# The last five weight units of each expert turn fetched through ScalarE's transfer queue

## The chip, the cores and the metric

The kernel runs on one core of one Trainium2 chip. The time is the device time of one execution, in microseconds (us); three runs of the kernel before gave a median of 2097.55 us (2097.33 to 2103.76). The core's engines are TensorE (PE), VectorE (DVE), ScalarE (ACT), GpSimd (POOL) and SyncE (SP). SP computes nothing here: it waits on semaphores and issues transfers.

## The reference, cut to what matters

One token block of 256 rows by 1024 columns goes through a first block (mLSTM and differential attention, then a mixture of 32 experts) and a second one (two layers with feed-forward, state space, retention and windowed attention). Only the mixture of experts matters here:

```python
gates = one_hot of the two chosen experts of each token, times their weights
for e in range(N_EXPERTS):                         # 32
    hid = jax.nn.silu(t @ w_eg[e]) * (t @ w_eu[e])   # 1024 x 512 each
    out = out + gates[:, e:e + 1] * (hid @ w_ed[e])  # 512 x 1024
```

All float32: 32 experts hold 201 MB of weights, and each weight is used once for at most a few tokens.

## The kernel before

**Turns and units.** The experts are worked off four at a time: a turn. With up to 32 tokens for each expert all tokens fit in one pass, and there are 8 turns, counted 0 to 7 here. The number is read from memory at run time, so each engine runs a hardware loop. The weights of a turn are 24 units of 128 x 2048 floats (1 MB): units 0 to 7 are the gate projection, 8 to 15 the up projection, 16 to 23 the down projection. TensorE multiplies each with four matmuls, one for each expert, 512 columns wide (L1452 for gate and up, L1484 for down; the profile shows each as two, so a unit is x8 in its rows and a pair x16) and counts the semaphore `used` up by one. I write 5(i) for unit 5 of turn i.

**Slots.** Nineteen slots hold units. Units 0 to 18 have a slot each (`slot_of`). Units 19 to 23 go into slots 2 to 6, when TensorE has read units 2 to 6 of the same turn; and units 2 to 6 of the next turn go there again when TensorE has read 19 to 23. The other slots are free for the next turn once its unit of this turn has been read. `read_out` gives the value of `used` from which a load may start. Neighbours are fetched in one transfer of 2 MB where they lie together: (0, 1) to (14, 15), (19, 20) and (21, 22); 16, 17, 18 and 23 go singly. A pair has one landing semaphore.

**Who fetches.** In `moe_loads` SP first fills the slots with units 0 to 18 of turn 0, during the attention stage. It then fetches 19 to 23 of turn 0, and in a loop over turns 1 to 7 all loads in the order of their numbers, each behind its own wait on `used`. An engine's instructions run in their order, so a load that must wait holds up those behind it. After the loop SP goes on to the units of the second block (L521), which use slots 0 to 5 again.

**What lies between gate/up and down.** After unit 15 TensorE turns the selection, gathers the tokens of the next turn (32 matmuls, L1422), waits for DVE's product `hid`, turns it (L1466), waits for ScalarE's copy, and then takes units 16 to 23, with four matmuls that sum rows into tokens (L1477) behind unit 21 and again behind 23. ScalarE has four steps in a turn (`moe_scalar`): Silu of the gate bank, two copies of turned tiles, and two copies of the down banks.

```python
def read_by(u):

    if u >= EXPERT_SLOTS:
        return LOADS + slot_of(u) + 1
    return (u + EXPERT_SLOTS - SHARED_FROM if u in range(SHARED_FROM, SHARED_FROM + LOADS - EXPERT_SLOTS) else u) + 1
```

Of the kernel before, what the change touches and what calls it, by code (L numbers as in the profile page):

```python
# [13 lines left out]
UNIT = 2048  # L14
# [13 lines left out]
QUADS = EXPERTS // QUAD  # L28
# [1252 lines left out]
EXPERT_SLOTS = 19  # L1281
# [6 lines left out]
EXPERT_LOADS = sorted(TOGETHER + [(16,), (17,), (18,), (23,)])  # L1288
BLOCKS = TOGETHER + [(16, 17), (18, 23)]
# [3 lines left out]
def slot_of(u):  # L1293

    return u if u < EXPERT_SLOTS else u - EXPERT_SLOTS + SHARED_FROM
# [7 lines left out]
def landing(u):  # L1303

    slot = slot_of(u)
    return slot - slot % 2 if slot < 16 else slot
# [9 lines left out]
# [7 lines that stand above are left out]
def read_out(turn, units):  # L1323

    return turn * LOADS + max(read_by(u) for u in units)
# [19 lines left out]
def since(n):  # L1345
    return n + 1
# [6 lines left out]
def raise_ahead(engine, M, name):  # L1353
    for n in AHEAD[name]:
        engine.sem_inc(M[n], 1)
# [39 lines left out]
                             bc(m.gcols[:, 4 * g:4 * g + 4], [P, 4, P]), ALU.mult)  # L1395


def moe_scalar(act, m, ps, M):
    raise_ahead(act, M, "scalar")
    turns = act.value_load(m.r.turns_i[0:1, 0:1], min_val=QUADS, max_val=QUADS * PASSES)  # L1400
    with act.Fori(0, turns) as i:
        act.wait_ge(M["used"], (i + 1) * LOADS + UP_UNIT)
        act.wait_ge(M["hidden"], since(i))
        act.activation(m.eg, ps[GATE][:], ACT.Silu).then_inc(M["gate_silu"], 1)
        act.wait_ge(M["turned"], since(i + 1))
        act.wait_ge(M["summed"], since(i * 4))
        act.activation(m.selgT, ps[TURN][:, 0:T], ACT.Copy).then_inc(M["selgT"], 1)
        act.wait_ge(M["hid_turned"], since(i + 1))
        act.activation(m.hidT, ps[TURN][:], ACT.Copy).then_inc(M["hidT"], 1)
        for n in range(2):  # L1410
            act.wait_ge(M["used"], (i + 1) * LOADS + DOWN_UNIT + 4 * (n + 1))
            act.activation(m.ym[:, n * 512:(n + 1) * 512], ps[DOWN + n][:], ACT.Copy).then_inc(M["rows"], 1)
    return turns
# [75 lines left out]
        sums(1)  # L1489


def moe_loads(sp, m, B, U, F, M, landed, experts):


    sp.sem_inc(M["used"], LOADS)

    def load(u, quad):
        block = [u in units for units in BLOCKS].index(True)
        at = BLOCKS[block].index(u) * UNIT
        sp.dma_start(m.expert_slots[slot_of(u)], experts[quad, block, :, at:at + UNIT]).then_inc(landed[landing(u)], 16)  # L1500

    def load_when_read(turn, units, quad):

        sp.wait_ge(M["used"], read_out(turn, units))
        if len(units) == 1:
            load(units[0], quad)
        else:
            sp.dma_start(m.expert_pairs[slot_of(units[0]) // 2], experts[quad, BLOCKS.index(units)]).then_inc(
                landed[landing(units[0])], 16)

    sp.wait_ge(*B.filled("ds1.1.1"))
    sp.wait_ge(*B.filled("ms.3"))
    for u in (6, 7, 8):
        load(u, 0)
    sp.wait_ge(*B.filled("daT.2"))
    for u in (9, 10):
        load(u, 0)
    sp.wait_ge(*B.filled("vdtok.1"))
    load(11, 0)


    def load_after(unit):
        sp.wait_ge(*U.given_back(unit))
        load(U.slot(unit), 0)

    load_after("z.0")
    sp.wait_ge(*F.at("d_var"))
    load(13, 0)
    load_after("z.1")
    sp.wait_ge(*B.filled("hT.1"))  # L1530
    load(14, 0)
    sp.wait_ge(*F.at("ym", 2))
    load(12, 0)
    sp.wait_ge(*B.filled("ydT.1"))
    load(15, 0)
    sp.wait_ge(*F.at("y_lo", 3))
    load(16, 0)
    for unit in OUT_SPLIT:
        load_after(unit)
        if unit == "out.1.0":  # L1540
            load(18, 0)
    sp.wait_ge(*B.filled("route"))
    load(17, 0)
    for units in EXPERT_LOADS:
        if units[0] >= EXPERT_SLOTS:
            load_when_read(0, units, 0)
    sp.wait_ge(*F.at("passes"))
    turns = sp.value_load(m.r.turns_i[0:1, 0:1], min_val=QUADS, max_val=QUADS * PASSES)
    with sp.Fori(1, turns) as i:
        quad = i % QUADS  # L1550
        for units in EXPERT_LOADS:
            load_when_read(i, units, bass.ds(quad, 1))
    return turns


# [20 lines left out]
def unit_hi(act, m, U, F, names, j, his):  # L1576

    if j >= len(his):
        act.wait_ge(*U.given_back(names[j - len(his)]))
    act.wait_ge(*U.landed(names[j]))  # L1580
    act.activation(his[j % len(his)], m.ring[U.slot(names[j])], ACT.Copy).then_inc(F["unit_hi"], 1)  # L1581
# [69 lines left out]
def ffn_split_names(f):  # L1651
    return ffn_unit_names(f)[WHOLE_UNITS:]
# [1327 lines left out]
def build(nc, x, const, first, second, layer, post, post2, normf, w_first, w_experts, w_layers, out):  # L2980
    with ExitStack() as ctx:
# [3 lines left out]
        def sem(name):  # L2985
            return ctx.enter_context(nc.semaphore(name))

        @contextmanager
        def both(dt):

            with ExitStack() as own:
                yield lambda name, n: own.enter_context(nc.sbuf_tensor(name, [P, n], dt))[:]

        m = lay_out(sb, both)
        ps = [ctx.enter_context(nc.psum_tensor(f"bank{b}", [P, 512], F32)) for b in range(BANKS)]
        full = [sem(f"bank{b}_full") for b in range(BANKS)]
        free = [sem(f"bank{b}_read") for b in range(BANKS)]
        landed = [sem(f"slot{s}_landed") for s in range(SLOTS)]
# [5 lines left out]
        M = {n: sem(f"moe_{n}") for n in ("sel", "selg", "gathered", "columns", "used", "gate_silu", "dve_step", "hidden",  # L3004
                                          "turned", "selgT", "hid_turned", "hidT", "rows", "summed", "added")}
# [6 lines left out]
        experts_landed = [sem(f"expert_slot{u}_landed") for u in range(EXPERT_SLOTS)]  # L3012

        def layer_parts(l):
            B = Banks(full, free, LAYER_JOBS, B1.after(), l)
            U = Units(landed, parts, LAYER_UNITS, LAYER_SLOTS, *U1.after(), B, l)
            G = Flags(lambda n: flags[n] if n in flags else flags.setdefault(n, sem(n)), "b_", LAYER_PER, l, LAYER_BEFORE)
            return B, U, G
# [7 lines left out]
        block = ctx.enter_context(nc.Block())  # L3026
# [67 lines left out]
        @block.scalar  # L3094
        def _(act):
            first = Chain(act, steps["act"])
            first_scalar(act, first, m, ps, B1, U1, F)
            act.wait_ge(*F.at("passes"))
            turns = moe_scalar(act, m, ps, M)
            for t in range(TT):  # L3100
                act.wait_ge(M["added"], turns * 4 + 2 + t)
                act.activation(m.spare[t], m.x[:, t, :], ACT.Square, scale=D ** -0.5,
                               accum_out=m.ss[:, t:t + 1]).then_inc(first_layer["f2.pss"], 1)
                act.wait_ge(*first_layer.at("f2.pss", t + 1))
                act.wait_ge(gained, t + 1)
                act.activation(m.spare[t], m.xn[:, t, :], ACT.Square, scale=D ** -0.5,
                               accum_out=m.pr[:, t:t + 1]).then_inc(first_layer["f2.ss"], 1)
            layers = [layer_parts(l) for l in range(LAYERS)]

            def first_columns(l):  # L3110

                B, U, G = layers[l]
                act.wait_ge(layer_loads, l * 16 + 16)
                ffn_columns_scalar(act, m, ps, B, G, "f1", m.lp["gpre1"], 0)

            def first_unit(l):
                B, U, G = layers[l]
                unit_hi(act, m, U, G, ffn_split_names("f1"), 0, m.whi_r)

            first_columns(0)  # L3120
            first_unit(0)
            for l in range(LAYERS):
                B, U, G = layers[l]
                step = Chain(act, steps["act"], first.n, ACT_STEPS, l)
                ffn_scalar(act, step, m, ps, B, U, G, "f1", m.lp["gpre1"], lambda j: mix_unit_scalar(act, m, U, G, j),
                           lambda t: mix_columns_scalar(act, m, ps, B, G, t))
                mix_scalar(act, step, m, ps, B, U, G,
                           lambda j: unit_hi(act, m, U, G, ffn_split_names("f2"), j, m.whi_r),
                           lambda t: ffn_columns_scalar(act, m, ps, B, G, "f2", m.lp["gpre2"], t))
                more = l + 1 < LAYERS  # L3130
                ffn_scalar(act, step, m, ps, B, U, G, "f2", m.lp["gpre2"], (lambda j: first_unit(l + 1)) if more else None,
                           (lambda t: first_columns(l + 1)) if more else None)
                assert step.n == ACT_STEPS, step.n
            for _, _, G in layers:
                close(G)
# [229 lines left out]
```

## Time and profile before

| What | Value |
|---|---|
| Median of 3 runs | 2097.55 us |
| The profiled execution's own time | 2095.58 us |
| Its span in the profile | 2093.8 us |
| PE busy | 1921.5 us (92% of the span) |
| Turn 0 to 7 of the experts on TensorE | 161.8 to 601.8 us |
| Moved by all transfers | 486.05 MB |

The span is 1.8 us shorter than the device time. Shares over the whole span hide the stages: the second block keeps TensorE full and leaves the transfers time to spare, the experts do the reverse. So the rows to read are those of the experts' stage, by slices and by single turns.

### The profile page before, as it was taken

To read this page: it belongs to the slowest core of one execution; us is meant where nothing else is said; L and a number is where in the kernel's file an instruction comes from. 1 tells how busy PE (TensorE), PEld (TensorE's weight loads), DVE (VectorE), ACT (ScalarE), POOL (GpSimd) and SP (SyncE) were. 2 spreads that over 40 slices of the span, in tenths; PEclk is the share of its full clock that TensorE was granted. 3 is DMA by queue.
4 is the path that set the end of the run, shared out by engine and by line. 5 is a ranking of instruction groups with operands and counts; after the bars stand their busy time and mean duration, and the time that the engine had idled before them with its cause. 6 is when DMAs were issued, how large, how long until landed. Compare 5 with 4: busy or idle time off the path is not lost. (4 is left out here: it accounts for less than half of the span.)

```text
span 2093.8 us, 29838 instructions
## 1 busy us (share of the span) xinstructions
PE 1921.5 (92%) x12410; PEld 1553.7 (74%) x12410; DVE 1147.3 (55%) x1587; ACT 884.6 (42%) x1290; POOL 47.1 (2%) x103
## 2 busy tenths in 40 slices
PE   7998676666689999999999999999999999999998
PEld 7983222121158887999999988888878999998887
DVE  6762110010147656468865676476664779656763
ACT  5531000000035444468653554354444677535542
POOL 0010000000010000000000000000000000000000
PEclk9999888888899999999999999999999999999999
DMA  7488999999994554543444655455545434455552
GB/s 284 173 310 332 427 427 426 426 428 426 428 393 146 226 197 173 189 142 121 172 149 154 224 190 193 161 181 202 200 165 198 162 121 152 143 180 204 184 199 80
DMA packets 56532, 486.05 MB, mean 232 GB/s; under 512 B 6272, under 2 KB 6272, under 8 KB 7392
## 3 DMA queue, kind: packets, MB, share of 16 engines
q1 hardware_dynamic: 55264, 476.24, 59.5%
q0 software_dynamic: 1152, 8.16, 1.0%
q8 instruction: 85, 1.39, 0.3%
q14 instruction: 31, 0.25, 0.0%
HBM read 483.33 MB, written 1.05 MB: 231 GB/s over the span
## 5 line engine op out<-in xcount | busy, mean ns | idle before, releaser
L1588 DVE TENSOR_TENSOR ring_parts<-ring,work_parts 128x2048 fp32r<-128x2048 f32 x178 | 407.4, 2291 | 204.1 <-ACT work_parts L1581 160.7
L1581 ACT ACTIVATE work_parts<-ring 128x2048 fp32r<-128x2048 f32 x128 | 244.5, 1912 | 142.0 <-PE bank L1711 80.3
L1610 PE MATMUL bank<-work_parts 128*128 128x256 f32 x1184 | 276.7, 283 | 0.8 <-DVE ring_parts L1588 0.8
L1610 PE MATMUL bank<-rows_parts,ring_parts 128*128 128x256 f32 x864 | 244.4, 283 | 0.0
L1610 PE MATMUL bank<-rows_parts,work_parts 128*128 128x256 f32 x800 | 227.8, 285 | 0.0
L1625 PE MATMUL bank<-work_parts 128*128 128x512 f32 x840 | 213.2, 393 | 0.0
L1610 PEld LDWEIGHTS bank<-work_parts 128*128 128x128 f32 x1184 | 206.6, 192 | 1.3 <-issue 1.1
L1623 PEld LDWEIGHTS bank<-work_parts,ring_parts 128*128 128x128 f32 x1280 | 174.6, 190 | 12.3
L1623 PE MATMUL bank<-work_parts,ring_parts 128*128 128x256 f32 x1280 | 178.5, 282 | 0.0
L1452 PE MATMUL bank<-work 128*32 128x512 f32 x640 | 108.3, 814 | 73.0 <-DMA work<-in_w_experts 73.0
L1625 PEld LDWEIGHTS bank<-work_parts 128*128 128x128 f32 x840 | 150.1, 189 | 26.2
L1610 PEld LDWEIGHTS bank<-rows_parts,ring_parts 128*128 128x128 f32 x864 | 165.8, 192 | 0.0
L1711 PE MATMUL bank<-work_parts 128*128 128x512 f32 x512 | 161.5, 389 | 0.0
L1588 DVE TENSOR_TENSOR ring_parts<-ring,columns_parts 128x2048 fp32r<-128x2048 f32 x56 | 128.2, 2290 | 56.5 <-ACT columns_parts L1581 25.2
L1610 PEld LDWEIGHTS bank<-rows_parts,work_parts 128*128 128x128 f32 x800 | 153.8, 192 | 3.1 <-issue 3.0
L1452 PEld LDWEIGHTS bank<-work 128*32 128x32 f32 x640 | 20.6, 129 | 159.8 <-DMA work<-in_w_experts 120.9
L1378 DVE TENSOR_TENSOR work<-work,bank 128x512 f32<-128x512 f32 x8 | 5.5, 690 | 241.8 <-PE bank L1452 241.8
L1711 PE MATMUL bank<-ring_parts,work_parts 128*128 128x512 f32 x352 | 136.9, 389 | 0.0
L1711 PEld LDWEIGHTS bank<-work_parts 128*128 128x128 f32 x512 | 96.1, 188 | 20.1
L1610 PE MATMUL bank<-work_parts,ring_parts 128*128 128x256 f32 x384 | 108.7, 283 | 0.0
L1610 PE MATMUL bank<-work_parts,columns_parts 128*128 128x256 f32 x448 | 107.2, 283 | 0.0
L1945 PE MATMUL bank<-work_parts 128*128 128x512 f32 x288 | 105.3, 389 | 0.0
(402 smaller groups left out, 3303.5 us busy)
## 6 DMA issues: line engine op xcount, KB each, us to landing
ring<-in_w_layers SPq DMA_DIRECT2D x242, 1024.0 KB, 4.8
ring<-in_w_experts SPq DMA_DIRECT2D x37, 2048.0 KB, 38.1
work<-in_w_experts SPq DMA_DIRECT2D x35, 2048.0 KB, 24.0
work<-in_w_experts SPq DMA_DIRECT2D x34, 1024.0 KB, 34.4
ring<-in_w_first SPq DMA_DIRECT2D x16, 1024.0 KB, 4.9
columns<-in_w_experts SPq DMA_DIRECT2D x8, 1024.0 KB, 36.3
ring<-in_w_experts SPq DMA_DIRECT2D x6, 1024.0 KB, 7.7
work<-in_post POOLq DMA_DIRECT2D x3, 1024.0 KB, 5.2
```

The costliest lines, as they stand in the source:

```text
L1378: dve.tensor_tensor(m.hid, m.eg, ps[UP][:], ALU.mult).then_inc(M["hidden"], 1)
L1452: mm = pe.matmul(ps[bank][rows_of(e), :], m.hc[:, k, rows_of(e)], w[:, e, :], start=k == 0, stop=k == KT - 1)
L1581: act.activation(his[j % len(his)], m.ring[U.slot(names[j])], ACT.Copy).then_inc(F["unit_hi"], 1)
L1588: dve.tensor_tensor(m.ring_r[slot], m.ring[slot], his[j % len(his)].bitcast(F32), ALU.subtract).then_inc(F["unit_lo"], 1)
L1610: mm = pe.matmul(out, w, x, start=k + n == 0, stop=k == KT - 1 and n == 2)
L1623: pe.matmul(bank[:, 0:T], lo[:, k, :], both[:, k, 0:T], start=False, stop=False)
L1625: mm = pe.matmul(bank[:], hi[:, k, :], both[:, k, :], start=False, stop=k == KT - 1)
L1711: mm = pe.matmul(ps[B.bank(job)][:], x, w, start=kk + q == 0, stop=kk == FT - 1 and q == 2)
L1945: mm = pe.matmul(ps[B.bank(job)][:], x, w, start=kk + n == 0, stop=kk == KT - 1 and n == 2)
```

## The change

SP no longer fetches units 19 to 23. In turn i ScalarE fetches them at the head of its own loop body, by the same three transfers, (19, 20), (21, 22) and 23, each behind the same wait as before. The bytes, the slots, the sizes and the waits of all loads stay. Loads issued by ScalarE go into another queue than those issued by SP.

```diff
-def moe_scalar(act, m, ps, M):
+def moe_scalar(act, m, ps, M, landed, experts):
     raise_ahead(act, M, "scalar")
     turns = act.value_load(m.r.turns_i[0:1, 0:1], min_val=QUADS, max_val=QUADS * PASSES)
     with act.Fori(0, turns) as i:
+        quad = i % QUADS
+        for units in EXPERT_LOADS:
+            if units[0] >= EXPERT_SLOTS:
+                load_when_read(act, m, M, landed, experts, i, units, bass.ds(quad, 1))
         act.wait_ge(M["used"], (i + 1) * LOADS + UP_UNIT)
...
+def load_when_read(eng, m, M, landed, experts, turn, units, quad):
+
+    eng.wait_ge(M["used"], read_out(turn, units))
+    if len(units) == 1:
+        load_expert_unit(eng, m, landed, experts, units[0], quad)
+    else:
+        eng.dma_start(m.expert_pairs[slot_of(units[0]) // 2], experts[quad, BLOCKS.index(units)]).then_inc(
+            landed[landing(units[0])], 16)
...
     load(17, 0)
-    for units in EXPERT_LOADS:
-        if units[0] >= EXPERT_SLOTS:
-            load_when_read(0, units, 0)
     sp.wait_ge(*F.at("passes"))
     turns = sp.value_load(m.r.turns_i[0:1, 0:1], min_val=QUADS, max_val=QUADS * PASSES)
     with sp.Fori(1, turns) as i:
         quad = i % QUADS
         for units in EXPERT_LOADS:
-            load_when_read(i, units, bass.ds(quad, 1))
+            if units[0] < EXPERT_SLOTS:
+                load_when_read(sp, m, M, landed, experts, i, units, bass.ds(quad, 1))
```

Below, SP's instructions before the change, from the load of unit 18 in its loop body to the end of the body (`work`, `ring` and `columns` are the memory areas that hold the slots; 128x4096 is a pair).

```order
L1500 ISA [waits moe_used]
L1500 DMA work<-in_w_experts 128x2048
L1504 REGISTER_ALU
L1508 ISA [waits moe_used]
L1508 DMA ring<-in_w_experts 128x4096
L1504 REGISTER_ALU
L1508 ISA [waits moe_used]
L1508 DMA ring<-in_w_experts 128x4096
L1504 REGISTER_ALU
L1500 ISA [waits moe_used]
L1500 DMA work<-in_w_experts 128x2048
L1549 REGISTER_ALU
```

The first load is unit 18, then come (19, 20), (21, 22) and 23. With the change the same end of the loop body reads:

```order
L1500 ISA [waits moe_used]
L1500 DMA columns<-in_w_experts 128x2048
L1505 REGISTER_ALU
L1500 ISA [waits moe_used]
L1500 DMA work<-in_w_experts 128x2048
L1556 REGISTER_ALU
```

These are units 17 and 18, and behind them the loop starts again with (0, 1) of the next turn: three loads and their waits have left SP. ScalarE's loop body began before the change with the load of its Silu table and the Silu:

```order
L1401 ISA
L1404 ACT_TABLE_LOAD [waits moe_hidden]
L1404 ACTIVATE work<-bank 128x512 [waits moe_used]
L1405 REGISTER_ALU
L1406 ISA [waits moe_turned]
```

With the change it begins with the three loads:

```order
L1509 ISA [waits moe_used]
L1509 DMA ring<-in_w_experts 128x4096
L1505 REGISTER_ALU
L1509 ISA [waits moe_used]
L1509 DMA ring<-in_w_experts 128x4096
L1505 REGISTER_ALU
L1500 ISA [waits moe_used]
L1500 DMA work<-in_w_experts 128x2048
L1406 ISA
L1408 ACT_TABLE_LOAD [waits moe_hidden]
```

The table load and the Silu now stand behind the wait for the reading of unit 6.

## Rows read from the trace of the kernel before

**Rows 1.** The page: busy share, and the span in 40 slices of 52 us.

```profile
PE 1921.5 (92%) x12410; PEld 1553.7 (74%) x12410; DVE 1147.3 (55%) x1587; ACT 884.6 (42%) x1290; POOL 47.1 (2%) x103
...
DMA  7488999999994554543444655455545434455552
GB/s 284 173 310 332 427 427 426 426 428 426 428 393 146 226 197 173 189 142 121 172 149 154 224 190 193 161 181 202 200 165 198 162 121 152 143 180 204 184 199 80
```

**Rows 2.** The page's costliest groups: busy, mean ns | idle before, and releaser.

```profile
L1452 PE MATMUL bank<-work 128*32 128x512 f32 x640 | 108.3, 814 | 73.0 <-DMA work<-in_w_experts 73.0
```

**Rows 3.** Stretches of the stage: us, busy of each engine, PEclk, DMA share, GB/s.

```profile
300.00:360.00 60.00, 40.76 (x248) 13.18 (x241) 6.13 (x13) 4.07 (x6) 0.00 (x0) 0.84 1.01 428
420.00:480.00 60.00, 39.21 (x240) 12.25 (x239) 6.25 (x14) 4.07 (x6) 0.00 (x0) 0.84 1.01 427
```

**Rows 4.** TensorE in order of time, turns 1, 3 and 7: start, length [idle before].

```profile
223.17 2.76 PE L1452 MATMUL bank<-work 128*32 128x512 f32 x16 [2.98 <-DMA work<-in_w_experts]
...
231.96 1.06 PE L1484 MATMUL bank<-work 128*32 128x512 f32 x8 [0.87 <-ACT work L1409]
...
336.19 3.13 PE L1452 MATMUL bank<-work 128*32 128x512 f32 x16 [2.98 <-DMA work<-in_w_experts]
341.09 3.64 PE L1452 MATMUL bank<-work 128*32 128x512 f32 x16 [1.77 <-DMA work<-in_w_experts]
...
351.11 1.07 PE L1484 MATMUL bank<-work 128*32 128x512 f32 x8 [0.90 <-ACT work L1409]
...
576.93 1.92 PE L1452 MATMUL bank<-work 128*32 128x512 f32 x16 [1.46 <-DMA work<-in_w_experts]
...
584.10 1.07 PE L1484 MATMUL bank<-work 128*32 128x512 f32 x8 [0.87 <-ACT work L1409]
...
599.82 1.98 PE L1477 MATMUL bank<-work 128*128 128x512 f32 x4 [0.80 <-ACT work L1412]
```

**Rows 5.** The same, the down units of turn 0.

```profile
181.00 1.07 PE L1484 MATMUL bank<-work 128*32 128x512 f32 x8 [0.87 <-ACT work L1409]
...
190.93 1.98 PE L1477 MATMUL bank<-work 128*128 128x512 f32 x4 [0.80 <-ACT work L1412]
```

**Rows 6.** SP's issues, each alone: (19, 20) of turn 0, then (0, 1), (2, 3), (4, 5) of turn 1.

```profile
165.50 0.33 SPq L1508 DMA_DIRECT2D ring<-in_w_experts  x1
...
169.65 0.36 SPq L1508 DMA_DIRECT2D ring<-in_w_experts  x1
...
185.70 0.34 SPq L1508 DMA_DIRECT2D ring<-in_w_experts  x1
...
189.47 0.33 SPq L1508 DMA_DIRECT2D ring<-in_w_experts  x1
```

**Rows 7.** Stretches of turn 0, columns as in rows 3.

```profile
165.00:170.00 5.00, 5.00 (x53) 1.51 (x46) 0.00 (x0) 0.60 (x1) 0.00 (x0) 1.00 0.73 229
184.00:190.00 6.00, 6.00 (x44) 1.63 (x36) 1.37 (x2) 0.60 (x1) 0.00 (x0) 1.00 0.67 205
```

**Rows 8.** The loads of line 1508: from issue to landing.

```profile
DMA to landing us min/median/max: 7.7/24.1/41.8
```

**Rows 9.** SP and its queue in order of time, turns 2 and 3.

```profile
296.63 8.80 SPq L1508 DMA_DIRECT2D ring<-in_w_experts  x2
305.97 2.82 SPq L1508 DMA_DIRECT2D work<-in_w_experts  x5
...
322.74 3.57 SPq L1500 DMA_DIRECT2D work<-in_w_experts  x1
```

**Rows 10.** A POOL transfer of 2.9 MB at the second block's start.

```profile
L3073 POOL DMA_DIRECT2D work<-in_second x1: 527/527/527, 611.0 to 611.0; - x1
...
DMA to landing us min/median/max: 12.9/12.9/12.9
```

**Rows 11.** The page: loads of the second block on SP's queue, the last column us to landing.

```profile
ring<-in_w_layers SPq DMA_DIRECT2D x242, 1024.0 KB, 4.8
```

**Rows 12.** Two such loads behind and beside POOL's transfer, from 620 to 625 us.

```profile
L521 SPq DMA_DIRECT2D ring<-in_w_layers x2: 327/328/328, 620.9 to 624.5; - x2
...
DMA to landing us min/median/max: 6.8/7.0/7.2
```

**Rows 13.** ScalarE in order of time, turn 4's end and turn 5's Silu.

```profile
424.49 1.28 ACT L1404 ACT_TABLE_LOAD   x1
442.95 0.60 ACT L1404 ACTIVATE work<-bank 128x512 f32<-128x512 f32 x1 [17.18 <-PE bank L1452]
```

More of the change, by code:

```diff
@@ L1489, in moe_tensor, with load_expert_unit @@
         sums(1)
+def load_expert_unit(eng, m, landed, experts, u, quad):
+    block = [u in units for units in BLOCKS].index(True)
+    at = BLOCKS[block].index(u) * UNIT
+    eng.dma_start(m.expert_slots[slot_of(u)], experts[quad, block, :, at:at + UNIT]).then_inc(landed[landing(u)], 16)
+def load_when_read(eng, m, M, landed, experts, turn, units, quad):
[5 more added lines that the diff above has]
+            landed[landing(units[0])], 16)
 def moe_loads(sp, m, B, U, F, M, landed, experts):
@@ L1497, in load @@
     def load(u, quad):
[L1498 to L1509, printed above, removed]
+        load_expert_unit(sp, m, landed, experts, u, quad)
     sp.wait_ge(*B.filled("ds1.1.1"))
@@ L3098, in _ @@
             act.wait_ge(*F.at("passes"))
-            turns = moe_scalar(act, m, ps, M)
+            turns = moe_scalar(act, m, ps, M, experts_landed, w_experts)
             for t in range(TT):
```

## The prediction

> **What bounds the kernel now.** I read the span by slices first, then the experts' stage by stretches, then TensorE and SP in order of time. The slices show two regimes [rows 1]: about 427 GB/s in nearly every slice of the experts' stage, 120 to 230 GB/s later, while PE is full there. So this change acts in the first regime. The costliest group that waits is the experts' matmul, and it waits for its weights [rows 2]. Inside the stage the transfer engines have no free time: DMA share 1.01 and 427 to 428 GB/s [rows 3], with PE busy 40 of 60 us. In order of time the weights come in pairs 4.90 us apart (336.19 and 341.09), and each row of TensorE ends an idle time with "<-DMA" [rows 4]. The last gate/up pair (14, 15) starts at 223.17 in turn 1 and at 576.93 in turn 7: 353.76 us for six turns, 58.96 a turn, 2.457 us a unit. That is 25.17 MB in 58.96 us, the 427 GB/s of the stretches. The stage is as long as its transfers take, as long as they never stop. So the question is not who issues a load, but whether a load is always queued, and which is still missing when TensorE ends.
>
> **Why the order matters.** Call L the landing of (14, 15) in a turn, where TensorE starts it. With one queue the loads land in their order, and at L ten units are still to come: 16 to 23 and the next (0, 1). The next load, (2, 3) of the next turn, needs the slots that hold 19 and 20, so it waits until TensorE has read 20; for turn 3 it is issued at 296.63, with (4, 5) in the same row, and the rest of the turn from 305.97 on, behind the wait for 23 [rows 9]. With ten units in hand, 24.6 us, the wait costs nothing.
>
> With two queues 19 to 23 leave that line. They are issued when 3, 5 and 6 are read, early in the turn, with fifteen or so units queued on SP. I take equal shares of the engines for two queues that both have work. Then the five are through when SP's queue has moved about as many, near unit 10, and nothing is on ScalarE's queue at L. What is left at L is 16, 17, 18, (0, 1): five units, 12.3 us. The five early units have pushed L itself back by 5 x 2.457 = 12.3 us.
>
> The Trainium skill ("DMA: Bandwidth & Descriptors", section "Queues, rings and completion order") says that each transfer engine takes turns between the queues with work, a packet at a time. By that rule the shares are near equal, and the sum is the one below; no row here shows two queues with a long backlog at once.
>
> **Step 1, the end of the last turn: +7.8 us.** L of turn 1 moves from 223.17 to 235.4, because 19 to 23 of turn 1 now come ahead of (14, 15). Before that nothing changes: turn 0 reads units that landed earlier, (2, 3) of turn 1 is issued at 185.70 [rows 6] when TensorE has read 20 of turn 0, at the same time as now, and (4, 5) and the rest behind it too. In turn 7 TensorE needs before the change 601.8 - 576.93 = 24.9 us from L to the end, since its down units arrive one by one [rows 4]. After it they are all there: from L to the start of 16 it takes 8.79, 10.02 and 7.17 us in the three turns shown, 8.5 in the mean of the seven (16 to 18 arrive in 7.4 us, in time), and from there to the end 192.9 - 181.0 = 11.9 us, as in turn 0, which waits for no transfer [rows 5]. That is 20.4 us. So the end moves by 12.3 - (24.9 - 20.4) = 7.8 us.
>
> **Step 2, the transfers run dry: 3.8 us in each of six turns, +22.8 us.** Turn 0 of the kernel before shows what happens there. From 165.50 to 169.65 SP issues seven units, 19 to 23 and (0, 1) [rows 6]; nothing is queued before them. The first stretch moves 229 GB/s x 5 us = 1.15 MB, which is 2.7 us of work, so the transfers run as if from 167.3, 1.8 us after the issue [rows 7]. Seven units last to 184.5. The next load is issued at 185.70. From 184 to 190 only 205 GB/s x 6 us = 1.23 MB or 2.9 us of work is done: 3.1 us are lost, 1.2 from the end of the work to the issue and 1.9 from the issue on. A pair needs 7.7 us from issue to landing [rows 8]; 1.8 + 4.9 leaves 1.0 from the last data to the landing.
>
> Now a turn from 1 to 6 after the change. The work in hand at L ends at L + 12.3 - 1.0 = L + 11.3. TensorE starts 16 at L + 8.5 and SP issues (2, 3) 4.7 us later (181.00 to 185.70, turn 0 again), at L + 13.2. It runs as if from L + 15.1. The gap is 15.1 - 11.3 = 3.8 us; with the shortest way from L to 16 (7.17) it is 2.5, with the longest (10.02) 5.3. (4, 5) follows 3.8 us behind (2, 3), less than the 4.9 us that a pair takes, so there is no second gap. TensorE is not late by that: it ends the turn at L + 20.4, (2, 3) lands at L + 21.0. The six ways from turn 1 to turn 7 lose 6 x 3.8 = 22.8 us; that from 0 to 1 loses what it loses now.
>
> **What costs nothing.** ScalarE takes over three issues of 0.33 us [rows 6] and their waits a turn. Queued behind them on ScalarE are the table load and the Silu. The table load, 1.28 us at the end of the turn before [rows 13], now comes after the reading of 6, and the Silu needs 7, read 0.9 us later: the Silu is up to 2 us late. The gate units are 20 us ahead of `hid`, which needs the up units: hidden. In turn 0, where all units are there, the Silu has still about 5 us. SP loses its waits on 3, 5 and 6 and comes earlier to (0, 1), which stands in the queue in any case. In turn 0 SP's (0, 1) goes out some 2 us ahead of 165.50, but (2, 3) waits for TensorE as before: no gain. Some of SP's issues already take up to 3.6 us instead of 0.33 [rows 9], with no effect, as the loads are queued long before they are needed. The second block's first loads keep their distance to the end of the stage, and its other waits are its own.
>
> **Sum.** 7.8 + 22.8 = 30.6 us. The profiled execution took 2095.58 us (span 2093.8), so 2126.2; the median of the runs is 2.0 above that execution, so 2128.2, and I say 2128. With the gap of 2.5 us it is 23 us slower than before, with 5.3 it is 40: its own range is 2120 to 2137.
>
> **Rivals.**
> 1. *The order of the queues does not matter* (the same bytes over the same engines; TensorE waits for each unit anyway): 2097. For it speaks the DMA share of 1.01 [rows 3], in which only total bytes seem to count. Against it speaks the gap in turn 0 [rows 7], which exists at seven units in hand. The Trainium skill, same page, section "Issuing engines are not separate DMA queues", says that loads issued on several engines interleave on the same 16 engines and only issue time is saved. By that rule alone the answer is 2097, as it tells of no change in order.
> 2. *ScalarE's queue gets a small share*, the one that ends not slower. If its share is s, the five units last for 5/s units of time, and SP reaches 15 after 12/(1 - s). ScalarE's queue still has work at L if s is under 5/17 = 0.29; near zero, 19 to 23 come in behind (0, 1), ten units are in hand at L, nothing runs dry and the end is as before: 2097 to 2098. The nearest row is a load of SP that met the end of a POOL transfer: 6.8 to 7.2 us against 4.8 [rows 10 to 12], which fits either share, since POOL still had some 2 us of its own work then.
> 3. *Step 1 without step 2*: TensorE reads 20 in time, because the clock or the gather happen to be fast. It needs L + 9.4 or less for the issue, 2.5 us less than the shortest case. 2105.
> 4. *Two queues cost the transfers themselves something.* The load beside POOL's took 2.4 us more, of which about 2.0 are POOL's own work; 0.4 to 1.0 us for each of three loads in eight turns is 10 to 24 us on top: 2138 to 2152.
> 5. *A gain*: the transfers move more than 427 GB/s with two queues. Nothing in the rows speaks for it, with a DMA share of 1.01 [rows 3]; a gain of 2% would be 8 us less on 410 us, and steps 1 and 2 would have to fail too: 2089.
>
> **Chances.** The forecast 0.70; rival 1 and 2 together 0.11 (0.05 and 0.06); rival 3 0.05; rival 4 0.10; rival 5 0.04. A difference under 0.3%, 6.3 us, can't be told from none here. So faster 0.04, same 0.11, slower 0.85. The range must reach into rival 3 below, 2104, and into the lower half of rival 4 above, 2144.
>
> **What would show it.** Step 1: in turn 7 the row of the last down unit follows the first by about 9 us with no "<-DMA" between them, and in turn 1 the pair (14, 15) starts near 235.4. Step 2: in stretches of 1 us the transfers stop once a turn, in turns 1 to 6, shortly before SP issues (2, 3), and (14, 15) comes every 62.8 us instead of 58.96. The shares: gate pairs 9 to 10 us apart early in a turn, 4.9 late. Rival 2 is right if the down units still come singly with "<-DMA" before them; rival 4 if the rate is below 427 in the mixed stretches. The forecast is wrong if the period stays within 1 us of 58.96.

## The result and the profile after

The changed kernel takes 2123.56 us in the median of four runs (2122.19 to 2127.34), the kernel before 2097.53 us. The ratio is 1.0121, with a 95% interval of 1.0107 to 1.0135: 26.0 us slower. The profiled execution took 2127.34 us, the longest of the four; 4.0 us of that stand ahead of turn 0 (165.83 against 161.81), in code that the change does not touch. Everything below is therefore counted from the start of turn 0. The experts' stage takes 466.3 us (165.83 to 632.12) against 440.0, so 26.3 us more, about as much as the medians differ; another 1.4 us of the profiled execution stand behind the stage.

The slices and the transfer queues of the page (packets, MB, share of the 16 transfer engines), which answer to [rows 1]:

```profile
PEclk9999777777789999999999999999999999999999
DMA  7487999999996454543445555544545433455552
GB/s 280 173 302 322 391 405 428 405 389 406 405 376 236 182 197 176 198 161 126 148 153 179 199 182 197 181 176 186 190 179 192 165 121 140 162 184 192 187 193 85
...
q1 hardware_dynamic: 51808, 434.30, 54.3%
q10 hardware_dynamic: 3456, 41.94, 4.6%
```

The second queue, q10, is there with 41.94 MB: eight turns of five units. The slices of the stage, a flat 427 before, now go up and down between 389 and 428, so the transfers have free time in most of them. TensorE in order of time, turn 3 and the end of turn 7, answers to [rows 4]:

```profile
335.56 3.25 PE L1456 MATMUL bank<-work 128*32 128x512 f32 x16 [4.66 <-DMA work<-in_w_experts]
345.36 3.47 PE L1456 MATMUL bank<-work 128*32 128x512 f32 x16 [6.55 <-DMA work<-in_w_experts]
353.66 3.64 PE L1456 MATMUL bank<-work 128*32 128x512 f32 x16 [4.82 <-DMA work<-in_w_experts]
359.50 3.23 PE L1456 MATMUL bank<-work 128*32 128x512 f32 x16 [2.20 <-DMA work<-in_w_experts]
364.41 1.92 PE L1456 MATMUL bank<-work 128*32 128x512 f32 x16 [1.68 <-DMA work<-in_w_experts]
...
371.58 1.07 PE L1488 MATMUL bank<-work 128*32 128x512 f32 x8 [0.86 <-ACT work L1413]
...
613.05 1.93 PE L1456 MATMUL bank<-work 128*32 128x512 f32 x16 [1.41 <-DMA work<-in_w_experts]
...
620.22 1.06 PE L1488 MATMUL bank<-work 128*32 128x512 f32 x8 [0.87 <-ACT work L1413]
621.10 1.04 PE L1488 MATMUL bank<-columns,work 128*32 128x512 f32 x8
621.95 1.05 PE L1488 MATMUL bank<-work 128*32 128x512 f32 x8
622.81 2.76 PE L1488 MATMUL bank<-ring,work 128*32 128x512 f32 x24
625.50 1.99 PE L1481 MATMUL bank<-work 128*128 128x512 f32 x4
627.42 1.07 PE L1488 MATMUL bank<-ring,work 128*32 128x512 f32 x8
628.30 1.04 PE L1488 MATMUL bank<-work 128*32 128x512 f32 x8
630.14 1.98 PE L1481 MATMUL bank<-work 128*128 128x512 f32 x4 [0.80 <-ACT work L1416]
```

The pairs from (6, 7) to (14, 15) of turn 3 stand 9.80, 8.30, 5.84 and 4.91 us apart instead of 4.90: the first share the engines one to one with ScalarE's loads, the last do not. ScalarE's last load, unit 23, is issued at 337.69 and lands 19.2 us later, at 356.9, ahead of L at 364.41. In the last turn all down units follow each other at TensorE's own pace, with no wait for a transfer: they landed long ago.

What happens between two turns is seen in stretches of 1 us behind the landing of (14, 15) at 302.81 (columns as in rows 3), with SP's row for (2, 3) and (4, 5) below:

```profile
312.00:313.00 1.00, 1.00 (x12) 0.27 (x8) 0.00 (x0) 0.00 (x0) 0.00 (x0) 1.00 1.04 442
313.00:314.00 1.00, 1.00 (x16) 0.40 (x12) 0.00 (x0) 0.31 (x1) 0.00 (x0) 1.00 0.62 262
314.00:315.00 1.00, 1.00 (x16) 0.14 (x5) 0.00 (x0) 0.28 (x1) 0.00 (x0) 1.00 0.08 33
315.00:316.00 1.00, 1.00 (x6) 0.49 (x3) 0.00 (x0) 0.00 (x0) 0.00 (x0) 1.00 1.26 213
316.00:317.00 1.00, 1.00 (x3) 0.19 (x1) 0.57 (x1) 0.00 (x0) 0.00 (x0) 1.00 0.35 98
317.00:318.00 1.00, 1.00 (x9) 0.29 (x12) 0.81 (x2) 0.00 (x0) 0.00 (x0) 1.00 0.88 360
...
312.00:318.00 6.00, 6.00 (x44) 1.77 (x40) 1.37 (x2) 0.60 (x1) 0.00 (x0) 1.00 0.70 235
```

```profile
314.68 4.11 SPq L1509 DMA_DIRECT2D ring<-in_w_experts  x2
```

The transfers run dry near 313.8, SP issues (2, 3) at 314.68, and the rate is back near 317. Over the six us 235 GB/s of 427 are moved: 2.7 us are lost. This is the picture of turn 0 of the kernel before [rows 7], now once between every two turns.

Counted from the start of turn 0, with L as in the prediction (the start of (14, 15)):

| | before | after |
|---|---|---|
| L of turn 1 | 61.36 | 73.68 |
| the six periods of L | 58.96 each | 63.30, 61.60, 61.60, 63.84, 61.61, 61.59 |
| L of turn 7 | 415.12 | 447.22 |
| from there to the end | 24.87 | 19.07 |
| stage | 440.0 | 466.3 |

So step 1 is 12.32 - (24.87 - 19.07) = 6.5 us, and step 2 is 373.54 - 353.76 = 19.8 us.

### The profile page after: what moved, and what is told of

It reads as the page before. It is cut to its first block and busy times, and to the rows that moved or that the text cites. A ratio compares the mean times of both kernels' runs of the same rounds, so it can differ in the third digit from the quotient of the medians.

```text
span 2125.5 us, 29849 instructions
## 1 busy us (share of the span) xinstructions
PE 1923.8 (91%) x12410; PEld 1557.5 (73%) x12410; DVE 1147.6 (54%) x1587; ACT 884.3 (42%) x1290; POOL 46.6 (2%) x103
## 3 DMA queue, kind: packets, MB, share of 16 engines
q10 hardware_dynamic: 3456, 41.94, 4.6%
## 5 line engine op out<-in xcount | busy, mean ns | idle before, releaser
L1456 PE MATMUL bank<-work 128*32 128x512 f32 x640 | 123.9, 921 | 139.6 <-DMA work<-in_w_experts 139.6
L1456 PEld LDWEIGHTS bank<-work 128*32 128x32 f32 x640 | 22.5, 145 | 243.9 <-DMA work<-in_w_experts 196.3
L1631 PEld LDWEIGHTS bank<-work_parts,ring_parts 128*128 128x128 f32 x1280 | 174.6, 190 | 12.3
## 6 DMA issues: line engine op xcount, KB each, us to landing
work<-in_w_experts ACTq DMA_DIRECT2D x8, 1024.0 KB, 19.2
```

The source lines that it names most:

```text
L1456: mm = pe.matmul(ps[bank][rows_of(e), :], m.hc[:, k, rows_of(e)], w[:, e, :], start=k == 0, stop=k == KT - 1)
L1631: pe.matmul(bank[:, 0:T], lo[:, k, :], both[:, k, 0:T], start=False, stop=False)
```

## The experiments

All are compared with the kernel before, on the same chip as itself; its median there is given. The stage is that of the one profiled execution. Differences of 1 to 2 us in one stage are not safe, as the way from L to unit 16 is 7.2 or about 8.8 us, and up to 10 us, with TensorE's clock. Stage and median can also tell different sizes of the same change, by up to 7 us (`scalar_late`: 22.5 us more in the stage, 15.1 in the median), as the profiled execution can lie at one end of its kernel's times.

**One queue, the order of two.** Is it the second queue or the order of landing?

```diff
+EARLY_ORDER = EXPERT_LOADS[:5] + EXPERT_LOADS[-3:] + EXPERT_LOADS[5:-3]
     with sp.Fori(1, turns) as i:            # moe_loads of the kernel before
-        for units in EXPERT_LOADS:
+        for units in EARLY_ORDER:
```

> SP alone issues all loads, as before the change, but in the loop (19, 20), (21, 22) and 23 stand ahead of (10, 11), so in the one queue they land at about the place that they took with two queues. Theory (the order of landing is the cause, not the second queue): the same two costs as the change. (14, 15) of turn 1 comes 12.3 us later than before, the period is 61.6 to 63.8 us instead of 58.96, the way from (14, 15) to the end is about 19 us in turn 7; in all 24 to 28 us slower than before, 2122 to 2126. Rival (two queues as such cost the transfers time): within 5 us of 2097.5. Rival (ScalarE's waits and issues cost): also 2097.5, since ScalarE issues nothing here.

Measured 2121.41 us against 2099.92 (ratio 1.0102, 1.0086 to 1.0117). L of turn 1 is at 73.58, the periods are 61.5 to 63.2, the way to the end is 19.08, the stage takes 466.7 us. The change had 73.68, 61.6 to 63.8, 19.07 and 466.3. By the medians that is 21.5 us slower, below the 24 to 28 that I had expected, though the stage is in its place. One queue in this order does in the stage what two do, and the rivals that blame the second queue or ScalarE's work fall: beyond the noise of 1 to 2 us nothing is left for them. TensorE, turn 7:

```profile
610.97 1.92 PE L1453 MATMUL bank<-work 128*32 128x512 f32 x16 [1.51 <-DMA work<-in_w_experts]
...
620.74 2.76 PE L1485 MATMUL bank<-ring,work 128*32 128x512 f32 x24
...
628.07 1.98 PE L1478 MATMUL bank<-work 128*128 128x512 f32 x4 [0.80 <-ACT work L1413]
```

Again units 19 to 21 follow in one row (x24) without a wait.

**The two steps apart.** Both with one queue; the last turn of SP's loop stands by itself. Its number comes from a second cell beside `turns_i`, which DVE fills (left out below).

```diff
...
+    last = sp.value_load(m.turns[0:1, 1:2], min_val=QUADS - 1, max_val=QUADS * PASSES - 1)
-    with sp.Fori(1, turns) as i:
+    with sp.Fori(1, last) as i:
         quad = i % QUADS
-        for units in EXPERT_LOADS:
+        for units in EXPERT_LOADS:      # last_turn_by_number: EARLY_ORDER
             load_when_read(i, units, bass.ds(quad, 1))
+    for units in EARLY_ORDER:           # last_turn_by_number: EXPERT_LOADS
+        load_when_read(last, units, QUADS - 1)
```

> One queue, and only in the last turn (19, 20), (21, 22) and 23 go ahead of (10, 11); turns 0 to 6 are as before the change. It takes step 1 by itself. Theory: periods 58.96 up to turn 6, (14, 15) of turn 7 is 12.3 us later, from there to the end 19 to 20.4 us instead of 24.9: the experts' stage, 440.0 us before, takes 446.5 to 448, 6.5 to 8 us more. Rival (the whole loss is the transfers running dry, the order in the last turn is free): 440.

Measured 2105.7 us against 2099.76 (1.0032, 1.0019 to 1.0044). The periods are 58.96, then 71.24 into turn 7, which is 12.3 more; the way to the end is 20.65, as that turn had 8.74 us to unit 16; the stage takes 448.1 us, 8.1 more, at the upper end of what I had expected.

> The counterpart, one queue: 19 to 23 ahead of (10, 11) in turns 1 to 6, and in turn 7 the order of the numbers. It takes step 2 by itself. Theory: (14, 15) of turns 1 to 6 as in the changed kernel, six gaps of 2.6 to 4.9 us, and an end 24.9 us behind (14, 15) of turn 7. The stage takes 456 to 463 us, 16 to 23 more than before, and with the 6.5 of the other run it gives the 26.3 of the change. Rival (the steps are not separate): the two do not add up to 26 within 3 us.

Measured 2114.0 us against 2099.76 (1.0076, 1.006 to 1.0092). L of turn 1 at 73.63, five periods of 61.3 to 61.6, then 48.99 into turn 7, as the early units are not ahead there; stage 456.2 us, 16.2 more. The two give 24.3 us in the stages, against 26.3: within the 3 us that I had set, and step 1 alone is not free. By the medians they give 5.9 and 14.2, so 20.2 us, against 21.5 for `one_queue_early`. The reason why the second is at the low end is in the rows from L to unit 16: 7.17 to 7.21 us in all six turns.

**More units in hand.** If the wait for 20 is what lets the transfers run dry, other loads ahead of it must cure it.

```diff
+FILLED_ORDER = [EXPERT_LOADS[0], EXPERT_LOADS[4]] + EXPERT_LOADS[1:4] + EXPERT_LOADS[5:]
     with sp.Fori(1, turns) as i:            # moe_loads of the changed kernel
         quad = i % QUADS
-        for units in EXPERT_LOADS:
+        for units in FILLED_ORDER:
             if units[0] < EXPERT_SLOTS:
```

> The changed kernel, and SP issues (8, 9) of the next turn ahead of (2, 3), so that two more units are in hand while SP waits for the reading of 20. Theory: seven units in hand at the landing of (14, 15) instead of five, 17.2 us, more than the 14 to 16 us that the reading of 20 and the restart take. The period goes back to 59.0 us; the dry stretch of turn 0 goes too, and with the earlier first load (14, 15) of turn 1 comes 4 to 5 us earlier than in the changed kernel. The later end of turn 7 stays. In all 1 to 4 us slower than before, 2099 to 2102. Rival (the two queues slow the transfers): 15 us or more slower than before, period above 61.

Measured 2104.81 us against 2099.92 (1.0029, 1.0019 to 1.004); stage 449.3 us. The periods are 59.71, 58.95, 59.56, 58.95, 58.96 and 60.48, so step 2 goes from 19.8 to 2.8 us by a change of order alone, with both queues in use. The total missed its range (2.8 us above it as a time, 0.9 as a difference), because L of turn 1 is at 71.89, where I had expected some 69. In turn 0 (8, 9) shared the engines with (21, 22), so 21 came late (TensorE waited 2.55 us for it), 22 was read late, and (4, 5) waited for that:

```profile
189.11 1.94 PE L1489 MATMUL bank<-ring,work 128*32 128x512 f32 x8 [2.55 <-DMA ring<-in_w_experts]
```

TensorE started 22 at 193.45 and SP issued (4, 5) at 194.71. Five us around that wait of SP show the transfers dry once more:

```profile
193.00:198.00 5.00, 4.20 (x22) 1.09 (x20) 1.75 (x3) 0.60 (x1) 0.00 (x0) 1.00 0.66 193
```

Filling one hole had made another, at the next wait of the same queue.

**Four units on ScalarE's queue.** A smaller dose: 23 goes back to SP, behind 18.

```diff
-            if units[0] >= EXPERT_SLOTS:      # moe_scalar
+            if units[0] in (19, 21):
...
+    load_when_read(sp, m, M, landed, experts, 0, (23,), 0)   # moe_loads, turn 0
...
-            if units[0] < EXPERT_SLOTS:       # moe_loads, in the loop
+            if units[0] not in (19, 21):
```

> Only (19, 20) and (21, 22) are issued by ScalarE; 23 goes back to SP, behind 18. Theory: six units in hand, 14.7 us. The gap shrinks by 2.46 us to about 0.2 in turns with the short way to unit 16 (7.2 us) and 1.7 to 2.3 in the others; (14, 15) of turn 1 is 9.8 us later than before, the way to the end stays about 19 us, so step 1 gives 4.0 us, step 2 about 4. In all 6 to 11 us slower than before, 2104 to 2108. Rival (a cost in proportion to the bytes on the second queue): four fifths of 26, 21 us, 2118.

Measured 2110.26 us against 2099.92 (1.0055, 1.0041 to 1.0069); stage 451.9 us, 11.9 more. L of turn 1 at 70.99 (9.6 later, 9.8 expected), the way to the end 19.08, so step 1 is 3.8. Step 2 is 8.1 us with periods of 59.5 to 60.6, twice what I expected: even in turns with the short way 0.6 to 1.5 us are lost. L of turn 2 is at 293.09, so by the prediction's way of counting the six units in hand end at 306.8 (14.7 us behind L, less 1.0). SP issued (2, 3) at 304.95, 1.9 us ahead of that, and still the rate dipped, without stopping:

```profile
303.00:309.00 6.00, 6.00 (x48) 1.63 (x36) 1.38 (x2) 0.60 (x1) 0.00 (x0) 1.00 0.94 366
```

366 of 427 GB/s over 6 us is 0.9 us. So something is lost already when the new load comes a little before the end of the old; why, no run shows. The rival (cost in proportion to the bytes, 21 us) is out: a fifth less on the queue took away more than half of the loss.

**ScalarE's loads late in the turn.** All three stay on ScalarE's queue and are issued behind the Silu, when 13 is read.

```diff
     with act.Fori(0, turns) as i:           # moe_scalar of the changed kernel
-        quad = i % QUADS
-        for units in EXPERT_LOADS:
-            if units[0] >= EXPERT_SLOTS:
-                load_when_read(act, m, M, landed, experts, i, units, bass.ds(quad, 1))
...
         act.activation(m.eg, ps[GATE][:], ACT.Silu).then_inc(M["gate_silu"], 1)
+        quad = i % QUADS
+        act.wait_ge(M["used"], (i + 1) * LOADS + 14)
+        for units in EXPERT_LOADS:
+            if units[0] >= EXPERT_SLOTS:
+                load_when_read(act, m, M, landed, experts, i, units, bass.ds(quad, 1))
```

> All three loads stay on ScalarE's queue, but it issues them behind its Silu and only when unit 13 of the turn has been read. Theory: they now run beside (14, 15) and later units, so (14, 15) is only two units late, and eight units are in hand behind it: no gap, period 59.0. The end of turn 7 is again set by the last landings, 0 to 2 us later than before. Turn 0 loses some 2 us, as its five units start 10 us later. In all 1 to 5 us slower than before, 2099 to 2102. Rival (two queues as such, or ScalarE's issues, cost): 15 to 26 us slower.

Measured 2114.99 us against 2099.92 (1.0073, 1.0059 to 1.0087): my expectation was wrong by 10 us and more, and the time is that of the rival by which the second queue or ScalarE's issues cost in themselves. L of turn 1 is at 63.81, but the periods are 60.2 to 61.7 and the way to the end is 31.2 us; stage 462.5. TensorE, from (14, 15) of turn 2 on, shows why:

```profile
287.51 3.62 PE L1457 MATMUL bank<-work 128*32 128x512 f32 x16 [2.98 <-DMA work<-in_w_experts]
...
296.38 1.06 PE L1489 MATMUL bank<-work 128*32 128x512 f32 x8 [0.87 <-ACT work L1414]
299.65 1.07 PE L1489 MATMUL bank<-columns,work 128*32 128x512 f32 x8 [2.20 <-DMA columns<-in_w_experts]
305.83 1.94 PE L1489 MATMUL bank<-work 128*32 128x512 f32 x8 [5.11 <-DMA work<-in_w_experts]
307.54 4.72 PE L1489 MATMUL bank<-ring,work 128*32 128x512 f32 x24
```

Unit 18 comes 18.3 us behind L, though it is only the third unit of SP's queue there. With equal shares by bytes six units would have passed by then, three of each queue, 14.7 us. TensorE waited 5.11 us for it, and its granted clock was 0.50 (1.2 GHz) from 305 to 311, so that 19 to 21 took 4.72 us instead of the 2.76 at full clock. By both it read 20 late, SP issued (2, 3) at 311.38, and by then the transfers had stopped:

```profile
309.00:315.00 6.00, 6.00 (x35) 1.58 (x31) 1.38 (x2) 0.60 (x1) 0.00 (x0) 0.79 0.75 255
```

**The same with single units.** SP's 16, 17, 18 have rows of 8 KB, ScalarE's pairs rows of 16 KB. If the queues take turns by rows, the pairs get two thirds.

```diff
-        for units in EXPERT_LOADS:            # moe_scalar of the kernel above
-            if units[0] >= EXPERT_SLOTS:
-                load_when_read(act, m, M, landed, experts, i, units, bass.ds(quad, 1))
+        for u in range(EXPERT_SLOTS, LOADS):
+            load_when_read(act, m, M, landed, experts, i, (u,), bass.ds(quad, 1))
...
+    if slot_of(u) in (2, 3, 4, 5):            # lands
+        return (turn * 3 + (4 if u >= EXPERT_SLOTS else 2)) * 16
```

> As scalar_late, but ScalarE fetches 19 to 23 as five single units, whose rows of 8 KB are as long as those of 16, 17, 18 on SP's queue; in scalar_late its pairs have rows of 16 KB, and 18 landed 18.3 us behind (14, 15), so that TensorE came late to 20 and the period was 61.3. Theory (the two queues take turns row by row, so the longer rows get two thirds of the rate): now equal shares, 18 lands about 14.7 us behind (14, 15), the reading of 20 comes before the work in hand ends, the period goes back to 59.0 us, and the way from (14, 15) of turn 7 to the end is about 26 us instead of 31.2. The stage takes 441 to 445 us, against 462.5 in scalar_late and 440.0 before. Rival (shares go by bytes whatever the rows, and two queues so late in the turn cost in themselves): period above 61, stage above 458.

Measured 2126.38 us against 2096.7 (1.013, 1.0112 to 1.0148), stage 471.0: as a stage, wrong by 26 us, and in the range of the rival. The share, though, came out as the rows say, and against that rival. 18 stands 13.7 us behind L (305.26 against 291.59), and SP issued (2, 3) at 309.93, in time. But then a second thing that I had overlooked took its place:

```profile
291.59 3.62 PE L1458 MATMUL bank<-work 128*32 128x512 f32 x16 [2.98 <-DMA work<-in_w_experts]
...
305.26 1.94 PE L1490 MATMUL bank<-work 128*32 128x512 f32 x8 [2.88 <-DMA work<-in_w_experts]
...
313.89 1.93 PE L1490 MATMUL bank<-ring,work 128*32 128x512 f32 x8 [4.16 <-DMA ring<-in_w_experts]
315.75 3.55 PE L1483 MATMUL bank<-work 128*128 128x512 f32 x4
319.24 1.07 PE L1490 MATMUL bank<-ring,work 128*32 128x512 f32 x8
```

Behind 18 SP's queue holds pairs, (0, 1) and (2, 3), and now it is their rows that are the longer ones; and as 21 and 22 share a semaphore, 21 waited for both. The four row-summing matmuls ahead of 22 took 3.55 us instead of 1.98 (granted clock 0.50). TensorE started 22 at 319.24, and SP issued (4, 5) at 320.50. By then the transfers had run dry:

```profile
320.00:321.00 1.00, 0.30 (x4) 0.00 (x0) 0.03 (x1) 0.00 (x0) 0.00 (x0) 1.00 0.05 16
```

They stopped about 28 us behind L; in `scalar_late` it was about 23. The dry stretch had moved by one load.

**Late loads, and more in hand.** Here the two findings are put together: `scalar_late` with the `FILLED_ORDER` on SP.

> As scalar_late (ScalarE issues its pairs when unit 13 is read), and SP issues (8, 9) of the next turn ahead of (2, 3). In scalar_late the transfers ran dry once a turn, 24 us behind (14, 15), since 18 shared with ScalarE's pairs and TensorE read 20 late. Theory: with two more units in hand nothing runs dry; the periods are 59.0 us instead of 61.3. The late end of turn 7 stays, 31 us from (14, 15). In turn 0 the two units fill most of the 7 us in which SP's queue was empty before ScalarE's loads, so (14, 15) of turn 1 stands at 59 to 62 us. The stage takes 444 to 448 us, 4 to 8 more than before, against 462.5. Rival (ScalarE's late loads cost for themselves, not through SP's wait): period above 61, stage above 456.

Measured 2104.97 us against 2097.29 (1.0035, 1.0024 to 1.0046); stage 444.8 us, in its range. All six periods are 58.93 to 58.96, L of turn 1 is at 60.94, the way to the end is still 30.2. With two units more in hand nothing runs dry, though 18 still comes late (18.5 us behind L in turn 2). So late loads on the second queue do not cost these turns anything in themselves, and the rival that both runs before had met in its number falls. What is left is the last turn.

**A version that beats both.** The kernel before has one dry stretch of its own, in turn 0. First `FILLED_ORDER` on its one queue, nothing else:

> The kernel before with one thing changed: SP issues (8, 9) of the next turn ahead of (2, 3). Theory: the dry stretch in turn 0 (3.1 us between 184 and 190) goes, since nine units are in hand while SP waits for the reading of 20; later turns are bound by the transfers as before. (14, 15) of turn 1 stands 58.3 us behind the start of turn 0 instead of 61.4, the stage takes 436.9 us, 3.1 less. Rival (the order of the early units costs TensorE time at the start of each turn, since (2, 3) lands 4.9 us later): 0 or slower.

Measured 2097.1 us against 2099.76 (0.9991, 0.9983 to 1.0), so a gain of its own is not shown; the stage takes 439.4 us, where I had expected 436.9. The stretch from 184 to 190, 205 GB/s before [rows 7], is full:

```profile
184.00:190.00 6.00, 6.00 (x44) 1.64 (x36) 1.37 (x2) 0.60 (x1) 0.00 (x0) 1.00 1.00 421
```

L of turn 1 comes at 59.10, 2.3 us earlier (3.1 expected), and L of turn 7 too. Of that the profiled execution keeps only 0.6 at the end of the stage: its row-summing matmuls ahead of unit 22 took 3.06 us instead of 1.98 (granted clock 0.63 in the mean from 593.5 to 596.5, 1.00 in the kernel before), and unit 21 ahead of them 1.64 instead of 1.07. The medians differ by 2.7 us.

Then (0, 1) of the next turn also goes ahead of (19, 20) in turn 0. In the loop it is issued at the end of the body, so the last turn of the loop stands by itself, as above.

```diff
+    load_when_read(1, FILLED_ORDER[0], 1)     # ahead of (19, 20) of turn 0
...
-    with sp.Fori(1, turns) as i:
+    with sp.Fori(1, last) as i:
         quad = i % QUADS
-        for units in EXPERT_LOADS:
+        for units in FILLED_ORDER[1:]:
             load_when_read(i, units, bass.ds(quad, 1))
+        load_when_read(i + 1, FILLED_ORDER[0], bass.ds((i + 1) % QUADS, 1))
+    for units in FILLED_ORDER[1:]:
+        load_when_read(last, units, QUADS - 1)
```

> The same, and (0, 1) of turn 1 is issued ahead of (19, 20) of turn 0, as its slots are read first; for this the last turn of SP's loop stands by itself. Theory: the transfers start again 1.7 us earlier in turn 0. (14, 15) of turn 1 at 56.5 us, the stage takes 435 us, 4.9 less than before. Rival: 436.9, if the earlier start only makes the transfers run dry sooner, before 20 is read.

Measured 2096.38 us against 2099.76, ratio 0.9981 (0.9971 to 0.9991), 4 us faster by the ratio. L of turn 1 is at 57.45, 3.9 us earlier, and L of turn 7 too. But the stage of the profiled execution takes 439.1 us, only 0.9 less, where I had expected 435: the way from L of turn 7 to the end is 27.9 us instead of 24.9, at a granted clock of 0.50 from 591.65 to 597.3.

```profile
593.51 3.78 PE L1479 MATMUL bank<-work 128*128 128x512 f32 x4
```

In the kernel before these four took 1.98 us. The gain thus rests on the times of all runs (the lowest of twelve is 2091.36 us, the lowest of 24 before it 2095.62) and is seen in the trace only up to L. It is the only version whose interval lies wholly below the kernel before. The gain over the one with the filled order alone is not shown: the two intervals overlap.

## Why the prediction was right

**The direction and the mechanism** held by its own steps. The shares are equal while both queues have pairs (9.80 us from (6, 7) to (8, 9), four units at 2.457), the five early units are through before L, and L of turn 1 moved by 12.32 us where I had 12.3. `one_queue_early` shows that the order alone gives the whole loss of the stage. One thing was luck: I took equal shares without asking for the length of the rows. They are equal here because what SP has in line beside ScalarE's pairs are pairs too; beside single units, as in `scalar_late`, they are not.

**Step 1** was put at 7.8 us and is 6.5. The push of L was right; the way from L of turn 7 to the end took 19.07 instead of 20.4 us, as that turn had the short way to 16 (7.17, I had used the mean of 8.5).

**Step 2** was put at 3.8 us in each of six turns, 22.8 in all, and is 19.8. For a given way the formula was near: 7.17 gives 2.64 (2.5 expected), 8.74 gives 4.34 (4.0), 9.29 gives 4.88 (4.6). What was mis-sized is the mean of the ways: four of six turns had 7.17 us. Before, two of seven had. The way depends on TensorE's clock when (14, 15) starts. In the changed kernel the granted clock is 1.00 (2.4 GHz) from 364.41 on, and the pair takes 1.92 us; at 239.51 it is 0.54 in the mean of the pair (1.2 GHz for nearly all of it), which takes 3.49. I had taken the old mix of the two for the new kernel, in which the waits lie elsewhere. With the measured ways, 7.79 in the mean of turns 1 to 6, the working gives 6 x 3.1 = 18.5 and 6.5 for step 1: 25.0 us.

**What costs nothing** did cost nothing visible. ScalarE's table load stands behind its three issues, the Silu comes later, and no row of TensorE waits for it.

**The rivals.** The rule that issuing from several engines only saves issue time (the Trainium skill, "DMA: Bandwidth & Descriptors", section "Issuing engines are not separate DMA queues") is true here for the rate: early in turn 3 of the changed kernel, with both queues at work, it is 430 GB/s in the mean, within 1% of what one queue had.

```profile
327.00:337.00 10.00, 4.71 (x24) 0.99 (x28) 0.00 (x0) 0.00 (x0) 0.00 (x0) 0.72 1.02 437
337.00:359.00 22.00, 8.93 (x44) 1.39 (x36) 0.00 (x0) 1.88 (x2) 0.00 (x0) 0.66 1.01 427
```

As a forecast of the time it is off by 26 us, as it leaves out what is in line behind what. The small share for ScalarE's queue did not come about. Step 1 without step 2 did not either: the transfers run dry even in the turns with the shortest way. Neither a cost nor a gain of two queues as such is seen: `one_queue_early` has the same stage within 0.5 us.

## What to carry to other kernels

In a stage bound by transfers, a queue is a promise of order: moving loads to another queue that is served at the same time lets them overtake, and what they overtake is what is needed next. Count two things at the moment when the issuing engine next has to wait for the computing one: the work still in hand, in us, and the way until that wait ends, plus the restart; keep the first the larger with some margin (with six units the two were about equal in the turns with the short way, and 0.6 to 1.5 us a turn were lost; with seven it was 2.8 us in all six turns), with other loads that are free to go ahead of the wait. In the last round nothing comes behind to hide a late unit, so there the order of landing should be the order of use.

## What the runs showed of the hardware

Two queues with work take turns by rows of a transfer, not by bytes. ScalarE's queue has 3456 packets for 24 loads in the changed kernel and 5760 for 40 in `scalar_late_single`, 144 a load in both, pair or single: one for each of the 128 rows and 16 more. Below, each queue (packets, MB, share) from 291 to 303 in `scalar_late` (rows of 16 KB on q10, 8 KB on q1), then from 293 to 303 in `scalar_late_single` (8 KB on both), then there from 305 to 309 (8 KB on q10, 16 KB on q1):

```profile
q10 hardware_dynamic: 228, 3.38, 66.2%
q1 hardware_dynamic: 231, 1.72, 34.2%
...
q1 hardware_dynamic: 291, 2.16, 51.8%
q10 hardware_dynamic: 286, 2.10, 50.4%
...
q1 hardware_dynamic: 70, 1.15, 67.3%
q10 hardware_dynamic: 69, 0.53, 31.9%
```

The packets are as many on either queue in all three, and the bytes go with the rows. So unit 18 came 18.3 us behind (14, 15) in `scalar_late` and 13.7 us in `scalar_late_single`. The Trainium skill ("DMA: Bandwidth & Descriptors", section "Queues, rings and completion order") says that an engine alternates between its queues a packet at a time, which agrees with these counts; it draws no conclusion for the shares. So merging two loads into one with rows twice as long also gives them two thirds of the rate beside shorter ones.

After an issue on an empty queue the transfers run as if at full rate from 1.8 to 1.9 us on, before and after the change. The rate at the restart comes in a burst, a lull and then nearly the full rate: 213, 98, 360 GB/s in the three stretches from 315 on.
